# Moving 64 tokens from the largest to the second largest role of a hybrid attention block on eight cores

**Profile.** One profiled execution on the slowest core, in us unless ns is written; L12 is line 12 of the kernel. 1 busy time (PEld: TensorE's weight loads), 2 busy tenths in 40 slices (PEclk: granted clock), 3 DMA queues, 4 the chain that ended last, 5 costly groups with the idle time before them and its releaser, 6 DMA issues.

```text
span 711.8 us, 10333 instructions; the slowest of 8 cores (678.4 to 711.8 us)
## 1 busy us (share of the span) xinstructions
PE 658.4 (92%) x3505; PEld 317.0 (45%) x3562; DVE 389.7 (55%) x648; ACT 348.3 (49%) x545; POOL 43.8 (6%) x82
## 2 busy tenths in 40 slices
PE   2699999999999989999999989889889899999995
PEld 0244555443344556454545534444434344444442
DVE  1549733436565754444556577877788343343344
ACT  1346411014466643677855687787885222222221
POOL 2501011100001011101000000000000000000000
PEclk9999999999999999999999999999999999999998
DMA  8999600531314368819210010101589555333413
GB/s 186 230 247 320 117 24 11 120 60 30 59 30 149 60 103 135 199 31 196 43 29 12 1 42 1 41 1 41 119 212 235 145 178 175 121 152 147 174 60 118
DMA packets 18732, 77.52 MB, mean 109 GB/s; under 512 B 3112, under 2 KB 4328, under 8 KB 15088
## 3 DMA queue, kind: packets, MB, share of 16 engines
q0 software_dynamic: 9248, 45.91, 30.8%
q1 hardware_dynamic: 9424, 30.86, 12.6%
HBM read 94.08 MB, written 11.53 MB: 148 GB/s over the span
## 4 chain that ended last, share of the span: by engine, by line
PE 79%; DMA 5%; issue 5%; ACT 5%; DVE 4%; POOL 1%; SPq 0%; POOLq 0%; DVEq 0%; ACTq 0%
PE psd L1345 79%; DMA wq_r<-wti 3%; DMA w_r<-wmk 2%; DVE gA_r L1836 1%; ACT rim_r L1795 1%; ACT pmb_r L1786 1%; ACT rim_r L1647 1%; ACT V_r L1769 1%; DMA qv_r<-qu_r 1%; DVE rim_r L1836 1%; SPq L2297 0%; DVE acc_r L1836 0%; ACT Qn_r L1769 0%; DVE psd L2036 0%; POOL xs_r L2178 0%
## 5 line engine op out<-in xcount | busy, mean ns | idle before, releaser
L1345 PE MATMUL psd<-x_r,w_r 128*128 128x512 bf16 (+1 forms) x1134 | 234.7, 361 | 1.6 <-issue 0.5
L1345 PEld LDWEIGHTS psd<-x_r,w_r 128*128 128x128 bf16 x1152 | 110.8, 98 | 115.4 <-issue 5.8
L1345 PE MATMUL psd<-wo_r,gA_r 128*128 128x512 bf16 x343 | 83.7, 384 | 2.9 <-DVE xo_r L1836 2.5
L1805 ACT ACTIVATE junk_r<-xo_r 128x512 f32<-128x512 f32 x44 | 27.7, 630 | 117.8 <-DVE xo_r L1836 117.8
L1786 ACT ACTIVATE pmb_r<-psd 128x768 bf16<-128x768 f32 (+2 forms) x80 | 66.7, 874 | 7.4 <-PE psd L1345 6.2
L1836 DVE TENSOR_TENSOR xo_r<-psd,xo_r 128x512 f32<-128x512 f32 x44 | 30.3, 689 | 71.8 <-PE psd L1345 71.8
L1345 PE MATMUL psd<-x_r,wkv_r 128*128 128x512 bf16 (+1 forms) x189 | 42.9, 386 | 19.1 <-DVE x_r L1845 15.6
L1345 PEld LDWEIGHTS psd<-wo_r,gA_r 128*128 128x128 bf16 x352 | 34.6, 99 | 44.5 <-issue 4.1
L1719 ACT ACTIVATE ze_r<-z_r 128x512 f32<-128x512 f32 (+1 forms) x48 | 28.3, 589 | 49.4 <-DVE z_r L1836 49.1
L1836 DVE TENSOR_TENSOR z_r<-psd,r_r 128x512 f32<-128x512 f32 (+1 forms) x48 | 30.5, 641 | 26.8 <-PE psd L1345 26.8
L1345 PE MATMUL psd<-wo_r,gS_r 128*128 128x512 bf16 x172 | 44.8, 380 | 0.2
(11 more groups left out here) (147 smaller groups left out, 813.7 us busy)
## 6 DMA issues: line engine op xcount, KB each, us to landing
w_r<-wti POOLq DMA_DIRECT2D x24, 512.0 KB, 8.2
xo_r<-xo SPq DMA_DIRECT2D x11, 1024.0 KB, 5.2
out<-xo_r SPq DMA_DIRECT2D x20, 512.0 KB, 2.8
xs_r<-xu POOLq DMA_DIRECT2D x8, 1024.0 KB, 27.4
wo_r<-wo POOLq DMA_DIRECT2D x4, 2048.0 KB, 21.5
w_r<-wmk POOLq DMA_DIRECT2D x8, 512.0 KB, 6.9
xs_r<-xu POOLq DMA_DIRECT2D x4, 768.0 KB, 42.6
wkv_r<-wkv POOLq DMA_DIRECT2D x4, 512.0 KB, 19.7
```

Of the source, the lines that this page charges most:

```text
L1345: return e.matmul(out, lhsT=l, rhs=r, start=s0, stop=s1, skip_group_check=True)
L1805: e.activation(out=M.t[R.ring("junk", n)][:, :], in_=x[:, c * 512:c * 512 + 512], func=AF.Square, accum_out=sv[:, c:c + 1]).then_inc(S["ac ...
```

**Starting point.**

| | before |
|---|---|
| median of 3 executions | 716.43 us (713.39 to 718.49) |
| profiled execution | 713.38 us |
| span of its slowest core (core 4, role 0) | 711.8 us |
| role 3 (cores 1, 5) | 696.8, 698.0 us |
| role 2 (cores 3, 7) | 699.8, 700.5 us |
| role 1 (cores 2, 6) | 678.4, 678.7 us |
| core 4: TensorE busy | 658.4 us, 92% |
| core 4: VectorE, ScalarE busy | 389.7 us (55%), 348.3 us (49%) |
| core 4: chain that ended last | TensorE 79%, DMA 5%, issue 5%, ScalarE 5%, VectorE 4% |

**Task.**

```python
def hybrid_layer(x, mem, ...):            # x (2, 4096, 2048), mem (2, 256, 2048), float32
    h = rms_norm(x, g_in)
    (c_q, c_kv, k_pe, z_mla, q_swa, k_swa, v_swa, z_swa, q_mem, z_mem) = split_cols(h @ w_in, IN_SIZES)
    # 8 heads, low-rank q and kv, rotary key; block-causal over 64-token chunks: all tokens before
    y_mla = mla_attention(c_q, c_kv, k_pe, g_q, g_kv, w_uq, w_ukv, cos, sin) * silu(z_mla)
    # 8 heads, window of 128 tokens in whole chunks, sinks and relative bias
    y_swa = swa_attention(q_swa, k_swa, v_swa, sinks, rel_table) * silu(z_swa)
    # 4 heads into 256 memory tokens
    y_mem = memory_attention(q_mem, rms_norm(mem, g_mem), w_mem_kv) * silu(z_mem)
    y = concatenate([y_mla, y_swa, y_mem], axis=-1) @ w_out
    return x + y                           # a last rms_norm closes the trunk
```

**Modification.** Role 0 gets 1344 tokens (before: 1408) and role 1 gets 1088 (before: 1024) from token 1344 on, which is in the middle of a tile of 128. Role 0 keeps its units of 4, 4 and 3 tiles, the last with 320 queries in place of 384. Role 1 had two own units of 4 tiles (512 queries each) and three units before its range (4, 4 and 3 tiles); it now has own units of 4, 3 and 2 tiles with 448, 384 and 256 queries, and 4, 4 and 2 tiles before. Both roles' last output tile has 64 tokens, and is computed as two halves of the model width on the upper and lower half of the array's columns; it stands third from the end. In role 1 the ring of x halves has two places (before: three), and the squares of the units before its range are spaced 2.6 us apart in the plan (before: 1.2).

```diff
-ROLES = ((0, 1408), (1408, 1024), (2432, 896), (3328, 768))
+ROLES = ((0, 1344), (1344, 1088), (2432, 896), (3328, 768))
...
-TUNE = ((14, 0, 1.2, 3, 8, 6, 1.0, 1), (8, 0, 1.2, 3, 8, 6, 1.0, 0), ...
+TUNE = ((14, 0, 1.2, 3, 8, 6, 1.0, 1), (8, 0, 2.6, 2, 8, 6, 1.0, 0), ...
...
     def half_tile(self, k):
-        return k * 128 + 64 == self.NT
+        return self.NT - k * 128 <= 64
+
+    def tile_at(self, k):
+        r = min(128, self.NT - 128 * k)
+        full = 64 if r <= 64 else 128
+        return 128 * k - (full - r), full, full - r
 
     def units_in(self, k):
-        return [u for u in range(self.no) if self.O0[u] < k * 128 + 128 and k * 128 < self.O0[u] + self.TQ[u]]
+        a, m, _ = self.tile_at(k)
+        return [u for u in range(self.no) if self.O0[u] < a + m and a < self.O0[u] + self.TQ[u]]
...
             if R.half_tile(t):
                 for kc in range(16):
                     for h in range(2):
-                        i = mm(M.ps(bs[0], 0, 512, 64 * h, 64 * h + 64), rows[kc][:, t * 128:t * 128 + 64],
+                        i = mm(M.ps(bs[0], 0, 512, 64 * h, 64 * h + 64), rows[kc][:, a:a + 64],
                                M.t["wo%d" % (c + 2 * h)][:, kc, :], kc == 0, kc == 15)
...
             if R.half_tile(t):
-                e.dma_start(out=dr["out"][t * 128:t * 128 + 64, 1024 * j:1024 * j + 1024],
-                            in_=x[64 * j:64 * j + 64, 0:1024]).then_inc(S[landed[op][0]], 16)
+                skip = R.tile_at(t)[2]
+                e.dma_start(out=dr["out"][t * 128:t * 128 + 64 - skip, 1024 * j:1024 * j + 1024],
+                            in_=x[64 * j + skip:64 * j + 64, 0:1024]).then_inc(S[landed[op][0]], 16)
```

More of the change, by code:

```diff
@@ L85 @@
 BEGIN, PARTED, LATE, MB_US, SWAP = 9.0, (12.0, 8.0, 12.0, 12.0), .2, 2.95, 6.0
-TUNE = ((14, 0, 1.2, 3, 8, 6, 1.0, 1), (8, 0, 1.2, 3, 8, 6, 1.0, 0), (10, 4, 2.6, 4, 5, 6, 0.3, 0), (8, 10, 2.6, 4, 7, 6, 0.6, 0))
+TUNE = ((14, 0, 1.2, 3, 8, 6, 1.0, 1), (8, 0, 2.6, 2, 8, 6, 1.0, 0), (10, 4, 2.6, 4, 5, 6, 0.3, 0), (8, 10, 2.6, 4, 7, 6, 0.6, 0))
 class Plan:
@@ L1617, in tensor @@
                 w.wait_ge("dve", tick["dve"]["yA", 3, u])
-            rows = [M.t["gA%d" % (a // 2)][:, a % 2, :] for a in range(8)]
-            rows += [M.t[g][:, a, :] for g in ("gS", "gM") for a in range(4)]
+            a = R.tile_at(t)[0]
+            rows = [M.t["gA%d" % (x // 2)][:, x % 2, :] for x in range(8)]
+            rows += [M.t[g][:, x, :] for g in ("gS", "gM") for x in range(4)]
             if R.half_tile(t):
@@ L1629, in tensor @@
                 for kc in range(16):
-                    i = mm(M.ps(bs[0], 0, 512), rows[kc][:, t * 128:t * 128 + 128], M.t["wo%d" % c][:, kc, :], kc == 0, kc == 15)
+                    i = mm(M.ps(bs[0], 0, 512), rows[kc][:, a:a + 128], M.t["wo%d" % c][:, kc, :], kc == 0, kc == 15)
             i.then_inc(S["pe"], 1)
@@ L2326, in sync @@
             else:
-                e.dma_start(out=dr["out"][t * 128:t * 128 + 128, 1024 * j:1024 * j + 1024],
-                            in_=x[:, 1024 * j:1024 * j + 1024]).then_inc(S[landed[op][0]], 16)
+                skip = R.tile_at(t)[2]
+                e.dma_start(out=dr["out"][t * 128:t * 128 + 128 - skip, 1024 * j:1024 * j + 1024],
+                            in_=x[skip:128, 1024 * j:1024 * j + 1024]).then_inc(S[landed[op][0]], 16)
         else:
@@ L2526, in _prepare @@
         xo.reshape(128 * NMAX, D)[:n] = xb[own_tok]
-        if n % 128:
+        if n % 128 > 64:
+            xo[n // 128] = xb[own_tok[-128:]]
+        elif n % 128:
             xo[n // 128, 0:64] = xb[own_tok[-64:]].reshape(64, 2, D // 2).transpose(1, 0, 2).reshape(64, D)
```

**After the run.** Slower: a run takes 1.9% more time than it did.

The kernel became slower: 728.66 us (median of four executions, 727.74 to 730.52) against 717.36 us (713.39 to 718.49) before, a ratio of 1.0189 with a 95% interval of 1.0146 to 1.0231.

A forecast was written before the change was run, and what follows sets the result against it. The slowest core, limited by TensorE, bounds the kernel: the second role's 678.4 us plus 32 (29.7 for columns, about 2 for more matmuls) is 710, less 4 for stalls 706; with 2 to 5 us above the span, 709 us, 702 to 719.

The forecast's parts named there:

- The columns: TensorE's streamed columns for 64 tokens: 65,000 fewer on the largest role, 28 us; 69,000 more on the second, 29.7 us.
- Half-width output matmuls: Output stage, half tile of 64 tokens: two half-width matmuls run side by side, saving the largest role 16,384 columns.
- The floor of 700 us: The core with 896 tokens stays at 700 us, below which the kernel cannot end.
- the price of the third unit: Second role, three own units in place of two: some 800 more matmuls, about 2 us.
- The 4 us taken back: Second role, TensorE stalls between 120 and 200 us: more own work to lay over the load takes back 4 us.
- The other side: Ring of two halves exposes each load wait, two later units cost 8 us each: 724 us; slower by over 1%, chance 0.10.
- The last step of the sum: From the slowest core's span to the kernel's time: earlier times lay 2 to 5 us above the span.

**Why the prediction was wrong.**

The forecast was 709 us, 702 to 719, a gain of about 1%; the kernel took 728.66 us, slower by 1.9%. The loss has one bearer: the core of the second role, which got 64 tokens more and went from 678.4 to 726.2 us. The largest role's core, which had set the time, gave up 27 us; the 33 us of room on the second role were overdrawn by 14. Of the 47.8 us on the second role some 30 are the columns of the 64 tokens, which the forecast had; the rest is above all the cut into a third unit, 13.6 us where it was measured alone, and output weights that came late, 7 us.

**The columns were right.** The forecast gave 28 us off the largest role and 29.7 us onto the second. The largest role's core came down from 711.8 to 684.4 us, forecast 684. On the second role, what is left of the 47.8 us after the two terms below is 47.8 - 13.6 - 7.0 = 27.2 us, against 29.7; that is by subtraction, and only as good as the two terms. Half-width output matmuls did run side by side (0.119 us each). The floor of 700 us from the core with 896 tokens was right as well (699.4).

**The step that failed is the price of the third unit.** The prediction put it as "Three own units of 448, 384 and 256 queries in place of two of 512 bring some 800 more matmuls, about 2 us". It counted the issue of shorter matmuls and nothing else. With the kernel before cut into three units, 1024 tokens as before, the second role's core took 692.0 us in place of 678.4: 13.6 us, of which 8.9 before the attention and 6.4 in it, while the output stage fell by 1.7. The issue itself was priced well: there were 1053 more matmuls, and 16 more of them for the same columns took 0.04 us more, which makes 2.6 us for all. What the sum left out are some 11 us that come with the third unit. Each unit has its own chain of statistics, its own ends of blocks in the attention, its own copies of keys and values, and another cut also gives another plan of the instruction order. How the 11 us divide among these is open. TensorE's waits that the profile names for core 6 in the attention rose only from 6.6 to 7.7 us, while that stage grew by 6.5 us; the rest sits in gaps between matmuls shorter than the pipeline, which a busy TensorE row doesn't show.

The 13.6 us were measured with units of 4, 2 and 2 tiles, not with the change's own 4, 3 and 2, and the stages do not carry over one by one. Beyond its columns the changed kernel lost 3.0 us before the attention, not 8.9, and 9.2 us in it, not 6.4. Of the difference in the attention 2.3 us are seen: TensorE changes 78 times, in place of 66, from score matmuls on the full height of the array to those on half of it, at some 0.19 us there and back beyond the streaming. What the change's own cut would cost at 1024 tokens was not tried, and neither was the wider spacing of the squares by itself.

**A second term was missing: the output weights came late.** The sum had no word on transfers in the output stage. The second role's attention now ends 35 us later, so its weight loads fall into the time of its neighbour's. TensorE waited 4.72 us for the last of them and then ran eight matmuls in 3.42 us in place of 1.89. Both ways of parting the loads, the second role's earlier or the third role's later, took 7.0 and 7.4 us off the output stage and brought the kernel from 728.66 to 720.17 and 720.26 us. That part of the loss is shown; it comes from where the loads fell, not from the work that moved.

**The 4 us taken back are not settled.** The prediction expected the stalls between 120 and 200 us to shrink, with more own work to lay over the load. There TensorE idles 4.3 us after, 7.4 before. But the next stretch got worse, from 3.0 us of idle time to 4.7, almost all in one wait of 4.7 us for the weights of the memory keys, and at a lower granted clock. Core 2, the last stretch before and then all three after:

```profile
200.00:240.00 40.00, 36.97 (x239) 22.51 (x242) 28.12 (x48) 23.28 (x36) 8.41 (x13) 0.96 0.73 126
```

```profile
120.00:160.00 40.00, 37.73 (x276) 20.74 (x273) 22.02 (x38) 19.03 (x27) 5.02 (x9) 0.96 0.56 102
160.00:200.00 40.00, 37.93 (x227) 17.65 (x228) 24.06 (x32) 22.09 (x29) 3.16 (x6) 1.00 0.36 78
200.00:240.00 40.00, 35.32 (x261) 24.54 (x259) 23.32 (x53) 24.74 (x42) 7.03 (x11) 0.91 0.81 152
```

Over the whole stage before the attention core 2 idles 29.7 us after and 32.3 before, its twin core 6 31.1 and 29.8. So idle time shows at most 2.6 us taken back, on one of the two cores. That the stage grew by only 3.0 us more than its columns, where the third unit alone had cost it 8.9, may be a gain of the kind that was forecast or a cheaper cut; no run parts the two.

**The other side was seen for a wrong reason.** The prediction named 724 us as the way to slower, by a ring of two halves that exposes each load. With the ring of three put back the core took 726.7 us (726.2 with two). The number was near by luck, the mechanism was not there.

The last step of the sum, from the core's span to the time, put 2 to 5 us on the span by comparing other executions with the profiled one; each execution's time lies some 1.5 us above the span of its own slowest core (727.74 above 726.2).

The sum with the measured terms is 678.4 + 29.7 (columns) + 13.6 (third unit) + 7.0 (late weights) = 728.7 us, measured 726.2. It is no proof of the terms: it comes out 6 us too high before the attention and 3 us too low in it, and the two errors partly cancel.

**What to carry to other kernels.**

When a balance between cores is moved, count the columns, but ask also whether the receiving core crosses a step: a third unit cost 13.6 us here with no token more, nearly half of what 64 tokens cost in columns. And ask when each core's large transfers will fall after the move: two cores that had issued the loads of the same weights some 30 us apart now issued them within some 4 us, and the one on the critical path paid 7 us for it. Moving either core's loads gave that back; moving the neighbour's cost the neighbour 18 us, for which it just had room. The room on the receiving core (33 us here) should be held against the sum of all three.

**What the runs showed of the hardware that was not expected.**

Two cores loading at once slow each other visibly: from 540 to 560 us one core moved 209 GB/s while its neighbour moved 185, and 231 GB/s while the neighbour, whose loads had been put off, moved 106, both times with its own DMA engines fully busy. Putting off core 3's loads took core 2 from 726.3 to 718.2 us and core 6, through core 7's, from 726.8 to 717.7 (medians of four and of nine executions), with not an instruction of theirs changed.

A wait of 4.7 us cost more than its length: the granted clock fell to 0.59 in the four microseconds after it, and with the wait removed the output stage was 7.0 us shorter. The other wait of that length on core 2 of the changed kernel, for the weights of the memory keys, shows the same; 16 matmuls behind it took 3.57 us, and 16 of the same kind a little later 1.91:

```profile
231.13 3.57 PE L1353 MATMUL psd<-xm_r,w_r 128*128 128x256 bf16 x16 [4.68 <-DMA w_r<-wmk]
...
237.57 1.91 PE L1353 MATMUL psd<-xm_r,w_r 128*128 128x256 bf16 x16
```

Shorter matmuls cost next to nothing by themselves: the same columns in 32 matmuls of 256 took 3.66 us and in 16 of 512 3.62.
